# A tenth place for expert weights, and large transfers moved from GpSimd to the sync engine

**Profiler page.** The page is one execution under the profiler, slowest core; times in us unless marked ns, Lnnn a source line. Parts: engine busy times, 40 slices in busy tenths (PEclk is TensorE's granted clock), DMA queues, the critical chain, the costliest instruction groups (busy, mean ns, idle before and its releaser), DMA issues.

```text
span 1490.1 us, 40389 instructions
## 1 busy us (share of the span) xinstructions
PE 1325.7 (89%) x16345; PEld 719.5 (48%) x16346; DVE 668.6 (45%) x1478; ACT 221.0 (15%) x485; POOL 65.4 (4%) x118
## 2 busy tenths in 40 slices
PE   5998989999999889999999797978877979888996
PEld 3455656466666544544444343434433434444443
DVE  2444547456542645444454343424332534443445
ACT  2135532311111110000000000000000000000002
POOL 2021410000011000000000000000000000000000
PEclk8999999999999799999999999989888999999999
DMA  9955992950294679699999999999999998998983
GB/s 327 332 173 182 365 401 95 375 192 1 64 356 189 241 311 421 256 430 429 429 429 429 428 428 427 428 429 428 429 429 429 428 428 358 430 427 345 424 341 127
DMA packets 66779, 506.36 MB, mean 340 GB/s; under 512 B 6720, under 2 KB 6984, under 8 KB 39876
## 3 DMA queue, kind: packets, MB, share of 16 engines
q1 hardware_dynamic: 59220, 482.82, 78.9%
q0 software_dynamic: 7504, 22.80, 4.6%
HBM read 500.48 MB, written 5.11 MB: 339 GB/s over the span
## 4 chain that ended last, share of the span: by engine, by line
PE 67%; DMA 24%; DVE 5%; issue 2%; ACT 1%; SPq 0%; POOL 0%; DVEq 0%; ACTq 0%
PE psum L625 63%; DMA region<-in_w_down 12%; DMA ring<-in_w_down 9%; PE psum L870 2%; DMA ring<-in_w_gu 2%; DMA ring<-in_w_ada 1%; DVE rstd L1803 1%; DVE region L1408 1%; DVE small L1593 0%; PE psum L902 0%; DVE region L1553 0%; DVE small L1557 0%; DVE ring L1811 0%; DVE region L1923 0%; ACT region L2316 0%
## 5 line engine op out<-in xcount | busy, mean ns | idle before, releaser
L625 PE MATMUL psum<-ring,cT 128*32 128x256 f32 (+1 forms) x5344 | 348.6, 406 | 65.0 <-DMA ring<-in_w_gu 47.0
L625 PEld LDWEIGHTS psum<-ring,cT 128*32 128x32 f32 x5344 | 172.8, 115 | 225.4 <-issue 75.1
L625 PE MATMUL psum<-region 128*32 128x256 f32 (+8 forms) x3402 | 254.0, 398 | 22.7 <-DMA region<-in_w_down 16.1
L2076 DVE TENSOR_TENSOR region<-region,psum 128x1280 f32<-128x1280 f32 x108 | 160.7, 1488 | 251.6 <-PE psum L625 251.6
L625 PE MATMUL psum<-ring,region 128*32 128x256 f32 (+3 forms) x2752 | 210.7, 382 | 14.2 <-DMA ring<-in_w_down 11.7
L625 PEld LDWEIGHTS psum<-region 128*32 128x32 f32 (+5 forms) x3402 | 114.9, 115 | 141.2 <-issue 75.9
L625 PE MATMUL psum<-region,ring 128*128 128x320 f32 x576 | 166.1, 445 | 0.1
L625 PEld LDWEIGHTS psum<-ring,region 128*32 128x32 f32 (+2 forms) x2752 | 110.9, 118 | 99.2 <-issue 49.2
L625 PEld LDWEIGHTS psum<-region,ring 128*128 128x128 f32 x576 | 110.2, 195 | 50.3 <-issue 9.4
L625 PE MATMUL psum<-region,cT 128*32 128x256 f32 x1952 | 120.1, 387 | 11.9 <-DMA region<-in_w_gu 11.9
L2198 ACT ACTIVATE region<-psum 128x512 f32<-128x512 f32 (+9 forms) x175 | 79.0, 457 | 317.8 <-PE psum L625 227.2
(11 more groups left out here) (372 smaller groups left out, 836.1 us busy)
## 6 DMA issues: line engine op xcount, KB each, us to landing
ring<-in_w_gu SPq DMA_DIRECT2D x95, 2048.0 KB, 21.1
region<-in_w_gu SPq DMA_DIRECT2D x33, 2048.0 KB, 27.3
ring<-in_w_down SPq DMA_DIRECT2D x32, 2048.0 KB, 20.2
region<-in_w_down SPq DMA_DIRECT2D x32, 2048.0 KB, 16.7
ring<-in_w_in SPq DMA_DIRECT2D x9, 2048.0 KB, 17.0
ring<-in_cache_k SPq DMA_DIRECT2D x64, 256.0 KB, 4.3
ring<-in_cache_v POOLq DMA_DIRECT2D x64, 256.0 KB, 5.9
ring<-in_w_ada SPq DMA_DIRECT2D x8, 2048.0 KB, 13.6
```

The lines of the kernel that those rows point to most:

```text
L625: return pe.matmul(out, lhsT, rhs, start=start, stop=stop, skip_group_check=True)
L2076: dve.tensor_tensor(acc_pairs[:, r], acc_pairs[:, r], psum[:, B_SUM:B_SUM + GROUPS, 0:NT], ALU.add)\
```

**Timings so far.**

- median of 3 runs: 1489.04 us (1485.4 to 1490.74)
- profiled execution: 1491.79 us
- its span in the trace: 1490.1 us
- TensorE matmul busy: 1325.7 us (89%)
- VectorE, ScalarE, GpSimd busy: 668.6, 221.0, 65.4 us
- moved by DMA: 506.36 MB, mean 340 GB/s
- hardware queue / software queue (GpSimd): 482.82 MB / 22.80 MB

**Computes.**

```python
mod = (silu(c) @ w_ada + b_ada)                      # shifts, scales, gates
h = rmsnorm(x, g_norm1) * (1 + sc1) + sh1
z = h @ w_in                                         # q, k, v, mLSTM q/k/v, gates
k_all = concat(cache_k[page_table], ka)              # 8 sequences x 8 pages x 128 rows
o = diff_attend(qa, k_all, v_all)                    # two softmaxes a head
hm, C, n, m = mlstm_chunkwise(q, k, v, log_i, log_f, C0, n0, m0)
x = x + gt1 * ((sigmoid(ga) * (o @ w_up_a) + sigmoid(gb) * (hm @ w_up_b)) @ w_out)
h = rmsnorm(x, g_norm2) * (1 + sc2) + sh2
topv, topi = top_k(h @ w_router + b_router, 4); w = softmax(topv)
for e in experts:                                    # 32, each 1024x2048 and 1024x1024 floats
    gu = h[tokens of e] @ w_gu[e] + b_gu[e]
    act = (clip(up) + 1) * min(gate, 7) * sigmoid(1.702 * gate)
    out[tokens of e] += w * (act @ w_down[e] + b_down[e])
y = rmsnorm(x + gt2 * out, g_final)
```

**Modification.**

- The descriptor memory of GpSimd's DMA is declared as 1024 bytes; a tensor `tenth` of 128 x 4096 floats is added, and `hmT` loses 64 columns. The places become ten, and the expert loop's body covers five experts instead of three (ten places then recur after five experts).
- The tenth place is the first in order; expert 0's first unit is requested before the wait for C.
- The sync engine requests the cached values too, in an order that alternates keys and values, and stores C once it is ready.
- ScalarE requests the eight gate columns of w_in and the router's weights, with semaphores of their own.

```diff
-FURTHER = 3
+FURTHER = 4
 PLACES = RING + FURTHER
-PERIOD = 3
+PERIOD = 5
...
-        hmT_wide = sb("hmT", [P, H * NT + 64])
+        hmT_wide = sb("hmT", [P, H * NT])
...
+        tenth = sb("tenth", [P, UNIT])
...
-        OPEN = REGION + KT * NT - FURTHER * UNIT
+        OPEN = REGION + KT * NT - (FURTHER - 1) * UNIT
...
-        place_slot = [order[0], None, None] + order[1:] + [None]
+        place_slot = [None, order[0], None, None] + order[1:] + [None]
...
-                at = OPEN + UNIT * i
-                places.append((region[:, at:at + UNIT], further_landed[i], 0))
+                at = OPEN + UNIT * (i - 1)
+                places.append((region[:, at:at + UNIT] if i else tenth[:], further_landed[i], 0))
...
             act.wait_ge(region_m, 1)
+            act.wait_ge(k_stored, 96)
+            with nc.allow_non_contiguous_dma(reason="eight gate columns"):
+                act.dma_start(w_if, W_IN.rearrange("(k p) c -> p k c", p=P)[:, :, 3584:3592])\
+                    .then_inc(gates_in, 16)
...
             act.wait_ge(hm_ready, 1)
+            act.dma_start(w_rt, I["w_router"].rearrange("(k p) e -> p k e", p=P)).then_inc(router_in, 16)
...
-            pool.wait_ge(page_in, 16)
-            for i, (name, n_dma) in enumerate(units):
-                if name[0] == "V":
-                    pool.wait_ge(*last_use[units[i - RING][0]])
-                    load_pages(pool, name)
...
-            pool.wait_ge(c_ready, H)
-            pool.dma_start(O["C_prompt"].rearrange("h d e -> d h e"), C_p).then_inc(state_out, 16)
-            pool.dma_start(O["C_sample"].rearrange("b h d e -> d (b h) e"), unit(("C", 0), 32))\
-                .then_inc(state_out, 16)
...
+            pages = [(w, b) for b in range(3) for w in "KV"] + [("K", 3)]
+            for b in range(3, NB):
+                pages += [("K", b + 1), ("V", b)] if b + 1 < NB else [("V", b)]
+            first_page = units.index((("K", 0), PAGES))
+            names = [name for name, _ in units]
+            names[first_page:first_page + 2 * NB] = pages
+            for name in names:
+                i = units.index((name, dict(units)[name]))
...
-                if name[0] == "V":
-                    continue
                 if i >= RING:
                     freed = units[i - RING][0]
                     if freed == ("C", 0):
-                        sp.wait_ge(state_out, 96)
+                        expert_unit(slice(0, 1), 0, 0)
+                        sp.wait_ge(c_ready, H)
+                        sp.dma_start(O["C_prompt"].rearrange("h d e -> d h e"), C_p).then_inc(c_out, 16)
+                        sp.dma_start(O["C_sample"].rearrange("b h d e -> d (b h) e"), unit(("C", 0), 32))\
+                            .then_inc(c_out, 16)
+                        sp.wait_ge(state_out, 64)
+                        sp.wait_ge(c_out, 32)
...
-                if name[0] == "K":
+                if name[0] in ("K", "V"):
                     load_pages(sp, name)
...
                     for i in range(RING):
                         if i < FURTHER:
-                            sp.wait_ge(unit_read[i + FURTHER], before)
+                            sp.wait_ge(unit_read[i + RING - FURTHER], before)
                         else:
                             sp.wait_ge(unit_read[i - FURTHER], last)
                         expert_unit(this, c + 2, i)
...
-    nc = _bacc.Bacc("TRN2", target_bir_lowering=False, num_devices=1)
+    nc = _bacc.Bacc("TRN2", target_bir_lowering=False, num_devices=1, dynamic_dma_scratch_size=1024)
```

More of the change, by code:

```diff
@@ L163, in build @@
         oT = sb("oT", [P, H, NT])
-        hmT_wide = sb("hmT", [P, H * NT + 64])
-        hmT = hmT_wide[:, 0:H * NT].rearrange("p (h t) -> p h t", h=H)
+        hmT_wide = sb("hmT", [P, H * NT])
+        hmT = hmT_wide[:].rearrange("p (h t) -> p h t", h=H)
         region = sb("region", [P, REGION + KT * NT])
         hT = region[:, REGION:REGION + KT * NT].rearrange("p (k t) -> p k t", k=KT)
+        tenth = sb("tenth", [P, UNIT])
         ints = sb("ints", [1, N_INTS], I32)
@@ L337, in build @@
         weight_hot = spare[0:3 * NE, 2 * NT:2 * NT + P]
-        wT = hmT_wide[:, 384:384 + NT]
-        split_rows = hmT_wide[:, 704:704 + 2 * NT]
+        wT = rstd[:]
+        split_rows = hmT_wide[:, 640:640 + 2 * NT]
         split_f32 = split_rows[0:3 * NE, :]
         x1_sq += [hmT_wide[:, 0:NT], hmT_wide[:, NT:2 * NT], last_sq]
-        route_const = hmT_wide[:, 704:704 + n_const - n_route]
+        route_const = hmT_wide[:, 640:640 + n_const - n_route]
         assert n_const - n_route <= 2 * NT
@@ L381, in build @@
         mrows_in = sem("mrows_in")
+        gates_in = sem("gates_in")
+        router_in = sem("router_in")
+        c_out = sem("c_out")
         moe_in = sem("moe_in")
@@ L556, in build @@
                 i = next(further)
-                at = OPEN + UNIT * i
-                places.append((region[:, at:at + UNIT], further_landed[i], 0))
+                at = OPEN + UNIT * (i - 1)
+                places.append((region[:, at:at + UNIT] if i else tenth[:], further_landed[i], 0))
             else:
                 places.append((ring[:, slot, :], unit_landed[slot], count[slot]))
-        last_units = RING * (NE - 2) + 3
+        last_units = RING * (NE - 2) + 2
         fin_words = places[last_units % PLACES][0]
@@ L957, in _ @@
             feature_major("qm", "qm", ALLB)
-            pe.wait_ge(mrows_in, 48)
+            pe.wait_ge(mrows_in, 32)
+            pe.wait_ge(gates_in, 16)
             out = claim(pe, ALLB, "gates")
@@ L1092, in sum_squares2 @@
                 return last
-            pe.wait_ge(moe_in, 64)
+            pe.wait_ge(moe_in, 48)
+            pe.wait_ge(router_in, 16)
             out = claim(pe, (6,), "shift_logits")
@@ L1648, in _ @@
             dve.wait_ge(*own(region_m))
-            dve.wait_ge(mrows_in, 48)
+            dve.wait_ge(mrows_in, 32)
             dve.wait_ge(*full("gates"))
@@ L1885, in _ @@
                 if m == 0:
-                    dve.wait_ge(moe_in, 64)
+                    dve.wait_ge(moe_in, 48)
                     dve.wait_ge(*full("shift_logits"))
@@ L2558, in _ @@
             pool.dma_start(n_rows[0:32, :], I["state_n"]).then_inc(mrows_in, 16)
-            with nc.allow_non_contiguous_dma(reason="eight gate columns"):
-                pool.dma_start(w_if, W_IN.rearrange("(k p) c -> p k c", p=P)[:, :, 3584:3592])\
-                    .then_inc(mrows_in, 16)
             for half in range(2):
@@ L2577, in _ @@
             pool.dma_start(O["n_sample"], n_rows[4:36, :]).then_inc(state_out, 16)
-            pool.wait_ge(state_out, 96)
+            pool.wait_ge(state_out, 64)
+            pool.wait_ge(c_out, 32)
             pool.wait_ge(hm_ready, 1)
@@ L2584, in _ @@
             pool.dma_start(cond_const, I["const"][:, n_cond:n_route]).then_inc(moe_in, 16)
-            pool.dma_start(w_rt, I["w_router"].rearrange("(k p) e -> p k e", p=P)).then_inc(moe_in, 16)
             pool.dma_start(b_rt, I["b_router"].to_broadcast([P, NE])).then_inc(moe_in, 16)
@@ L2609, in _, with send_unit, expert_unit @@
             sp.dma_start(ints[0:1, 0:64], I["page_table"]).then_inc(page_in, 16)
-            for i, (name, n_dma) in enumerate(units):
+            gu = I["w_gu"].rearrange("e (p c j) f -> e c p j f", c=4, j=2)
+            dn = I["w_down"].rearrange("e (p h r) f -> e h p r f", h=2, r=4)
+            def send_unit(i, expert, dst):
+                if i < 4:
+                    src = gu[expert, i].rearrange("o p j f -> p o (j f)")
+                else:
+                    src = dn[expert, i - 4].rearrange("o p r f -> p o (r f)")
+                dst = dst.rearrange("p (o f) -> p o f", o=1)
+                return sp.dma_start(dst, src)
+            def expert_unit(expert, k, i):
+                words, landed_sem, _ = place(RING * k + i)
+                send_unit(i, expert, words).then_inc(landed_sem, 16)
+            pages = [(w, b) for b in range(3) for w in "KV"] + [("K", 3)]
[6 more added lines that the diff above has]
+                i = units.index((name, dict(units)[name]))
                 if name == ("v", 0):
@@ L2643, in _ @@
                     sp.dma_start(unit(name, a), src).then_inc(unit_landed[s], 16)
[L2645 to L2660, removed]
             for n, slot in enumerate(place_slot):
+                if n == 0:
+                    continue
                 if slot is not None:
                     sp.wait_ge(*last_use[freed_by[slot]])
-                elif n == 1:
+                elif n == 2:
                     sp.wait_ge(hm_ready, 1)
```

**After the run.** New time over old: 1.0157, so slower.

| | before | after |
|---|---|---|
| median | 1488.38 us (1485.4 to 1490.74) | 1511.66 us (1502.96 to 1519.38) |
| ratio after / before | | 1.0157 (95%: 1.0117 to 1.0197) |
| profiled execution | 1491.79 us | 1519.38 us |
| its span | 1490.1 us | 1517.0 us |

A forecast was written before the change was run, and what follows sets the result against it. After about 500 us the prediction saw two alternating limits: weight arrival at 428 to 430 GB/s, and TensorE with all places in use. It took 1489.0 less 14.7 (three times 4.9) to about 1475 us, range 1466 to 1485.

The forecast's parts named there:

- The failed step: Decode stage: the sync engine sends 16 pages per sequence within 10.4 us, 0.65 us each, with three sequences fetched ahead.
- The figure that the prediction leaned on: Sync engine's key requests before the change: 48 pages in 86.8 us, its waits for free places included.
- its strongest way to a slower kernel: Decode stage: pages at 1.15 us, 18.4 against 10.4 us; five sequences lose 8 us each; near 1515 us; chance slower 0.06.
- the gate columns' move to ScalarE: Gate columns of w_in, requested by ScalarE: worth about 1 us.
- The tenth place: Weight transfers run one unit, 4.9 us, further ahead in each of three pauses: 14.7 us gained.
- three pauses of the transfers: Slices 16, 33 and 36: full places pause transfers, worth 15.0, 6.2 and 7.3 us; places run empty again between them.

**Why the prediction was wrong.**

The main cause is the step that moved the cached values to the sync engine. That move alone, with all else as before, took 1512.19 us, a ratio of 1.0153 (1.011 to 1.0196), against 1.0157 for the whole change. The rest of what the change does ahead of the expert loop adds nothing measurable to it: all of that, with nine places and a body of three experts, took 1512.43 us.

**The failed step.** The prediction said that the sync engine must now send 16 pages in the 10.4 us that a sequence takes, 0.65 us each, and "I expect that to hold". It did not: with the values moved alone, a page costs 1.09 us from request to request, of which 0.33 us is the request and 0.42 us two steps on the register that holds the page's number. A sequence needs 17.4 us. In this stretch the chain of waits, which ran through TensorE, VectorE and ScalarE before, runs through the sync engine's requests, and the decode stage ends 13.4 us late. The figure that the prediction leaned on, 48 key pages in 86.8 us, was a merged line of 1.81 us a page with waits inside; it can't show that 0.65 us is possible. A narrower look at the same trace of the kernel before would have settled it (start us, us):

```profile
92.33 7.18 SPq L610 DMA_DIRECT2D ring<-in_cache_k  x7
```

Seven pages one after the other, 7.18 us from the start of the first request to the end of the last, are 1.14 us from request to request.

The prediction did name this as its strongest way to a slower kernel, with 1.15 us a page and an end near 1515 us; 1511.66 us was measured. The mechanism of that rival was right, and its chance was put far too low. That its time came so near is luck: it took 40 us of loss (five sequences at 8 us) less a gain of 14.7 us, and the runs show about 22 us of loss and no gain left over. The stage ended 13.4 us late and not 40; pages fetched ahead may have hidden the rest, which no run took apart.

**What it drags behind it.** The prediction put the gate columns' move to ScalarE at a gain of about 1 us. By itself that move changes nothing measurable (1486.88 us, ratio 0.9981, 0.9954 to 1.0009), and the 32 KB land in 2.6 us. In the changed kernel they land after 13.0 us. With the values moved and the columns left on GpSimd they were late too, on the chain for 7.65 us: the units that follow the pages are requested over 20 us later and are still under way. TensorE idles, and its granted clock falls from 1.00 to 0.50, the lower of its two levels: in the changed kernel the 32 matmuls of the columns take 4.42 us instead of 2.34. At the entry of the expert loop the lag is 20.9 us with the values moved alone, 25.0 us in the profiled execution of the whole change, and 13.9 us in that of the change without tenth place and longer body. The 11 us between the last two, which do the same ahead of the loop, were not taken apart.

**The tenth place.** The prediction counted 4.9 us for each of three pauses of the transfers, 14.7 us. With the loop written out in one pass in both kernels, ten places take 914.6 us of loop and nine take 931.1: 16.4 us. The size was sound, but in part by luck. The first and longest of the three pauses, near 615 us, did not become shorter (14.5 us with nine places, 14.8 with ten): in the 45 us ahead of it TensorE was 98% busy with nine places too, so the places had not run empty before it, which the prediction had assumed. Three later pauses became shorter by 3.1, 6.3 and 6.2 us, and the last of them, near 1435 us in the kernel before (7.3 us), the prediction had not counted.

**The term that is missing.** The ten places only recur after five experts, so the loop's body grew from three experts to five. The prediction gave this no price. A body of six alone, with nine places, took 1507.41 us (ratio 1.011, 1.0072 to 1.0148) and 16.3 us more of loop, with a pause of 6.7 to 7.9 us at each return and 97 instruction packets instead of 35. In the changed kernel, with a body of five, each of the five returns shows a pause of 5.8 to 7.3 us; after the first of them 32 matmuls take 3.45 us instead of 1.93, at a granted clock of 0.50, the lower level, where TensorE had worked at 1.00 before the pause. The loop takes 920.2 us against 918.4 before, so by difference the longer body took about 16.4 + 1.8 = 18 us, all that the tenth place gave. A body of five with nine places was not run.

That the pause is a fetch of instructions is an inference. The packets of the instruction queue fit it. Written out in one pass, 27 more experts than a body of three add 53 packets, about two an expert. Five passes of six experts add 62 to the 35 and six passes of five add 64, about what thirty experts fetched anew would take; ten passes of three, with 35 packets in all, can't have fetched thirty anew.

The Trainium skill, Runtime: NRT & Kernel Launch, section Instruction fetch mechanics, says that TensorE's instruction memory holds 2048 instructions and that a taken branch to a target outside the window that is held stalls for a fetch. As an estimate from that page, taking the 2048 as that window, an expert's 242 matmuls and 242 weight loads are 484 instructions: three experts are 1452 and fit, five are 2420 and six 2904 and don't. The traces agree in where the pauses stand (none of 7 us with three, one at every return with five and with six).

By that section of the Trainium skill the fetch of straight code is mostly hidden. Here thirty experts in one pass, without a return, cost 11.6 us against the kernel before; how much of that is fetch no run shows.

The sum for the profiled execution: about 25 us lost in front, 16 us won by the tenth place, 18 us lost by the longer body, 27 us in all. The 18 us are the difference that is left, so that the sum closes is no proof of it; the medians give 23 us.

**What to carry to other kernels.**

Price a queue's requests one by one before giving it twice as many, from rows without waits inside: here 1.09 us times 16 pages was 17.4 us, longer than the 10.4 us in which the stage used them up. When a buffer is bought by taking memory from another engine, the time that this engine's work costs elsewhere belongs in the sum. When a buffer count forces a longer loop body, look at the instruction queue and at TensorE's unexplained pauses at the return; here, by difference, they ate a gain of 16 us. And before counting a pause of the transfers as one that another buffer shortens, check that TensorE waits for weights ahead of it.

**What the runs showed of the hardware.**

- A page request with its address from a table cost the sync engine 1.09 us and GpSimd 1.15 us. The Trainium skill, DMA: Bandwidth & Descriptors, section Issuing engine by pattern, calls the sync and scalar engines' way generally faster; for requests of this kind the trace shows a difference of 0.06 us.
- With 1024 bytes of descriptor memory declared, GpSimd sent seven or eight pages of 256 KB and then stood still for 5.0 to 7.4 us, again and again; in the kernel before it sent sixteen without such a pause. That the memory is the cause was not run by itself.
- A body of three experts returned in about 1 us, one of five in 5.8 to 7.3 us, one of six in 6.7 to 7.9 us. In the pause TensorE's granted clock fell from 1.00 to 0.50, its lower level, and the 32 matmuls behind it took 3.45 to 3.64 us instead of 1.93.
- Thirty experts written out without a return had no such pause, yet ran 0.7% slower than ten passes of three. Only part of that, transfers at 426 instead of 428 GB/s, is seen.
- A transfer of 32 KB on ScalarE's queue landed in 2.6 us when the transfers had stood at 0 GB/s, and in 13.0 us when they moved 294 to 410 GB/s.
